# The S5 back rotation: from VectorE into extra matmuls and GpSimd products

**Profile.** One profiled execution on the slowest core, in us unless ns is written; L12 is line 12 of the kernel. 1 busy time (PEld: TensorE's weight loads), 2 busy tenths in 40 slices (PEclk: granted clock), 3 DMA queues, 4 the chain that ended last, 5 costly groups with the idle time before them and its releaser, 6 DMA issues.

```text
span 1875.6 us, 28993 instructions
## 1 busy us (share of the span) xinstructions
PE 1730.1 (92%) x11690; PEld 1587.5 (85%) x11696; DVE 1155.8 (62%) x1422; ACT 794.9 (42%) x958; POOL 225.4 (12%) x301
## 2 busy tenths in 40 slices
PE   2799899989998999899999778999999999889998
PEld 2788799977987999789988677999989999779997
DVE  6778777787666444656656673655555556545554
ACT  1546333335444334443434534443353435444442
POOL 2100100000000000089607100000000000300000
PEclk9999899999998999899999768999999999789999
DMA  9863678774634555365553301655545555315652
GB/s 311 296 210 128 226 268 312 268 247 141 219 113 157 179 188 189 115 191 170 189 178 120 106 23 46 207 179 183 177 156 181 178 187 171 113 54 193 200 177 93
DMA packets 221351, 330.10 MB, mean 176 GB/s; under 512 B 6265, under 2 KB 183002, under 8 KB 221282
## 3 DMA queue, kind: packets, MB, share of 16 engines
q1 hardware_dynamic: 205896, 276.85, 44.6%
q0 software_dynamic: 14832, 52.12, 8.1%
q10 hardware_dynamic: 554, 0.17, 0.0%
HBM read 328.03 MB, written 1.09 MB: 175 GB/s over the span
## 4 chain that ended last, share of the span: by engine, by line
PE 77%; DVE 13%; ACT 4%; DMA 3%; issue 2%; SPq 0%; POOL 0%; ACTq 0%; DVEq 0%; POOLq 0%
PE bank L1933 38%; PE bank L1977 22%; PE bank L1965 5%; PE bank L1946 3%; DMA s_late<-in_w_ada 3%; DVE s_late L1422 2%; DVE s_wL L1405 2%; ACT s_wH L1011 2%; PE bank L2090 1%; PE bank L2082 1%; PE bank L2081 1%; DVE s_small L1706 1%; DVE s_mix L545 1%; PE bank L2025 1%; PE bank L448 0%
## 5 line engine op out<-in xcount | busy, mean ns | idle before, releaser
L1405 DVE TENSOR_TENSOR s_wL<-s_raw,s_wH 128x2048 fp32r<-128x2048 f32 x254 | 586.6, 2313 | 350.5 <-ACT s_wH L1011 349.4
L1933 PE MATMUL bank<-s_hH,s_wH 128*128 128x256 f32 x2240 | 643.7, 287 | 12.7 <-DVE s_hL L1452 5.5
L1933 PE MATMUL bank<-s_hL,s_wH 128*128 128x256 f32 x2240 | 639.7, 286 | 0.0
L1933 PE MATMUL bank<-s_hH,s_wL 128*128 128x256 f32 x2240 | 639.6, 286 | 0.0
L1011 ACT ACTIVATE s_wH<-s_raw 128x2048 fp32r<-128x2048 f32 x254 | 483.9, 1906 | 174.8 <-PE bank L1977 145.3
L1933 PEld LDWEIGHTS bank<-s_hH,s_wH 128*128 128x128 f32 x2240 | 435.4, 194 | 18.1 <-issue 15.1
L1933 PEld LDWEIGHTS bank<-s_hL,s_wH 128*128 128x128 f32 x2240 | 435.7, 195 | 2.5 <-issue 0.2
L1933 PEld LDWEIGHTS bank<-s_hH,s_wL 128*128 128x128 f32 x2240 | 435.3, 194 | 0.0
L1977 PE MATMUL bank<-s_wH,s_aH 128*128 128x512 f32 x480 | 188.1, 392 | 0.0
L1977 PE MATMUL bank<-s_wL,s_aH 128*128 128x512 f32 x480 | 187.7, 391 | 0.0
L1977 PE MATMUL bank<-s_wH,s_aL 128*128 128x512 f32 x480 | 187.0, 390 | 0.0
(11 more groups left out here) (438 smaller groups left out, 2257.9 us busy)
## 6 DMA issues: line engine op xcount, KB each, us to landing
s_raw<-in_w_ffn_in SPq DMA_DIRECT2D x44, 1024.0 KB, 5.1
s_raw<-in_ffn_w_gate SPq DMA_DIRECT2D x44, 1024.0 KB, 5.1
s_raw<-in_ffn_w_up SPq DMA_DIRECT2D x44, 1024.0 KB, 5.1
s_raw<-in_ffn_w_down SPq DMA_DIRECT2D x44, 1024.0 KB, 5.0
s_late<-in_w_ada POOLq DMA_DIRECT2D x20, 2048.0 KB, 9.8
s_raw<-in_w_ffn_out SPq DMA_DIRECT2D x22, 1024.0 KB, 5.0
s_raw<-in_w_in_ab SPq DMA_DIRECT2D x12, 1024.0 KB, 9.5
s_raw<-in_w_in_cd SPq DMA_DIRECT2D x12, 1024.0 KB, 7.7
```

The lines of the kernel that those rows point to most:

```text
L1405: TTn(wL[:, slot, :], raw[:, slot, :], wH[:, slot, :].bitcast(F32), ALU.subtract).then_inc(lo_ready, 1)
L1933: last = mm(dst[:, ft * T:ft * T + T], w, h[:, k, :], start=(k == 0 and i == 0), stop=(k == KC - 1 and i == 2))
```

**Old kernel.**

| what | value |
|---|---|
| median of 3 runs | 1874.28 us (1871.76 to 1877.59) |
| the profiled execution's own time | 1877.59 us |
| its span in the trace | 1875.6 us |
| TensorE busy (matmul) | 1730.1 us, 92% |
| VectorE busy | 1155.8 us, 62% |
| ScalarE busy | 794.9 us, 42% |
| GpSimd busy | 225.4 us, 12% |
| chain that ended last, by engine | PE 77%, DVE 13%, ACT 4%, DMA 3% |

**Computes.**

```python
def _s5_mixer(u, ...):
    ...
    drive_re = jnp.einsum('bsgi,gpi->sbgp', uf, bb_re)
    drive_im = jnp.einsum('bsgi,gpi->sbgp', uf, bb_im)
    ...
    _, _, h_re, h_im = lax.associative_scan(
        _complex_affine_combine, (dec_re, dec_im, drive_re, drive_im), axis=0)
    y = (jnp.einsum('gip,sbgp->bsgi', c_re.astype(f32), h_re)
         - jnp.einsum('gip,sbgp->bsgi', c_im.astype(f32), h_im)
         + d_skip.astype(f32) * uf)
    y = y.reshape(bsz, s, S5_WIDTH)
    gate = jax.nn.gelu(y) @ w_glu.astype(f32) + b_glu.astype(f32)
    return (y * jax.nn.sigmoid(gate)).astype(u.dtype)
```

**Change tried.**

- VectorE no longer turns a half's scanned states z back. It writes two products of the second scan, w = (z1*c5, -z1*s5), and GpSimd writes the two of the first scan, p = (z0*c5, z0*s5). TensorE sums them by linearity: four state matmuls per tile in place of two.
- The local (ML) matmuls are issued per tile, within the half, behind the waits for that half's products; before, those of both halves came ahead of these waits.
- GpSimd clears SD and ML in two instructions ahead of the loads of the readout matrix; before, twelve clears came after those loads, behind a wait for the row factors of the feed-forward f1a.
- The row sums of f1a are issued after its first weight unit, as in the other feed-forwards of that kind; before, after its second.

```diff
--- before.py
+++ after.py
@@ -424,20 +424,18 @@
                                   uR[:, 8 * h + n, :], start=True, stop=True)
                 last.then_inc(ev("s5_drive"), 1)
             transposed("o_even", nat, 4)
-            pe.wait_ge(ev("y_read"), 2)
+            pe.wait_ge(ev("ssd_done"), 1)
             pe.wait_ge(ev("local_ready"), 1)
             for h in range(2):
-                for i in range(8):
-                    mm(bank[h][:, CHUNKS * i:CHUNKS * i + CHUNKS], ML[:, 8 * h + i, :], uR[:, 8 * h + i, :], start=(i == 0),
-                       stop=False, skip_group_check=True)
-            for h in range(2):
-                pe.wait_ge(ev("s5_states"), h + 1)
+                pe.wait_ge(ev("s5_mine"), h + 1)
+                pe.wait_ge(ev("s5_lower"), h + 1)
                 for i in range(8):
                     n, at = 8 * h + i, CHUNKS * i
                     back = slice(CHUNKS * i, CHUNKS * i + CHUNKS - 1)
-                    for ri in range(2):
-                        last = mm(bank[h][:, at + 1:at + CHUNKS], SO[:, ri, n, :], s5a[h][:, ri, back], start=False,
-                                  stop=(ri == 1), skip_group_check=True)
+                    mm(bank[h][:, at:at + CHUNKS], ML[:, n, :], uR[:, n, :], start=True, stop=False)
+                    for k, (ri, z) in enumerate(((0, s5p[h][:, 0, back]), (0, s5d[h][:, 1, back]),
+                                                 (1, s5p[h][:, 1, back]), (1, s5d[h][:, 0, back]))):
+                        last = mm(bank[h][:, at + 1:at + CHUNKS], SO[:, ri, n, :], z, start=False, stop=(k == 3))
                 last.then_inc(ev("s5_out"), 1)
             pe.wait_ge(ev("gelu_done"), 4)
             pe.wait_ge(ev("glu_in"), 16)
@@ -589,8 +587,7 @@
                 y = nat[:, tt, 0:512]
                 heads = lambda z: z.rearrange("p (h d) -> p h d", d=HD)
                 step(TTn(heads(y), heads(xsn[:, tt, :]), dsk.unsqueeze(2).to_broadcast([P, 8, HD]), ALU.mult))
-                TTn(y, y, bank[tt][:], ALU.add).then_inc(ev("y_read"), 1)
-                dve.wait_ge(ev("y_read"), tt + 1)
+                step(TTn(y, y, bank[tt][:], ALU.add))
                 step(TTn(y, y, zn[:, tt, :], ALU.mult))
                 step(TTn(xdt[:, tt, :], y, y, ALU.mult))
             dve.reduce_sum(hstat[:, 0, 0:4], xdt.rearrange("p a (g d) -> p (a g) d", g=2), AX.X).then_inc(ev("ssd_var"), 1)
@@ -615,15 +612,10 @@
                 step(TTn(w[:, 1, :], re, s5, ALU.mult))
                 TTn(z[:, 0, :], z[:, 0, :], w[:, 0, :], ALU.add)
                 step(TTn(z[:, 1, :], z[:, 1, :], w[:, 1, :], ALU.subtract))
-                dve.tensor_tensor_scan(z[:, 0, :], mag, z[:, 0, :], 0.0, ALU.mult, ALU.add)
+                dve.tensor_tensor_scan(z[:, 0, :], mag, z[:, 0, :], 0.0, ALU.mult, ALU.add).then_inc(ev("s5_lo"), 1)
                 step(dve.tensor_tensor_scan(z[:, 1, :], mag, z[:, 1, :], 0.0, ALU.mult, ALU.add))
-                p = s5p[h]
-                TTn(w[:, 0, :], z[:, 1, :], s5, ALU.mult)
-                TTn(w[:, 1, :], z[:, 0, :], s5, ALU.mult)
-                TTn(p[:, 0, :], z[:, 0, :], c5, ALU.mult)
-                step(TTn(p[:, 1, :], z[:, 1, :], c5, ALU.mult))
-                TTn(z[:, 0, :], p[:, 0, :], w[:, 0, :], ALU.subtract)
-                TTn(z[:, 1, :], p[:, 1, :], w[:, 1, :], ALU.add).then_inc(ev("s5_states"), 1)
+                TTn(w[:, 0, :], z[:, 1, :], c5, ALU.mult)
+                STT(w[:, 1, :], z[:, 1, :], -1.0, s5, ALU.mult, ALU.mult).then_inc(ev("s5_mine"), 1)
             transposed("o_even", lambda c: cols[:, C_SSDN + c:C_SSDN + c + 1], groups=2, direct=True)
             for h in range(2):
                 dve.wait_ge(ev("s5_out"), h + 1)
@@ -889,6 +881,8 @@
             load(bbin[:, 0], a["s5_b_re_2"][0].rearrange("(n g) p i -> (g p) n i", g=2), ev("s5_in"))
             load(bbin[:, 1], a["s5_b_im_2"][0].rearrange("(n g) p i -> (g p) n i", g=2), ev("s5_in"))
             pool.memset(Cpad[:], 0.0).then_inc(ev("cpad_zero"), 1)
+            step(pool.memset(SD, 0.0))
+            step(pool.memset(ML, 0.0))
             pool.wait_ge(ev("cpad_zero"), 1)
             for ri, c in enumerate(("s5_c_re_2", "s5_c_im_2")):
                 for g in range(8):
@@ -904,11 +898,6 @@
                 step(pool.tensor_tensor(tmp[1], u[1], w[0], ALU.mult))
                 step(pool.tensor_tensor(dst[1], tmp[0], tmp[1], ALU.add))
 
-            pool.wait_ge(row_ready, RMS["f1a"] + 1)
-            for n in range(0, 16, 4):
-                step(pool.memset(SD[:, 0, n:n + 4, :], 0.0))
-                step(pool.memset(SD[:, 1, n:n + 4, :], 0.0))
-                step(pool.memset(ML[:, n:n + 4, :], 0.0))
             for q in range(4):
                 r = slice(32 * q, 32 * q + 32)
                 step(pool.tensor_copy(idq[r, :], ident[r, r]))
@@ -986,6 +975,13 @@
 
             pool.wait_ge(ev("ssd_done"), 1)
             load(wglu, a["s5_w_glu_2"][0].rearrange("(k p) n -> p k n", p=P), ev("glu_in"))
+            for h in range(2):
+                pool.wait_ge(ev("s5_lo"), h + 1)
+                if h:
+                    pool.wait_ge(ev("s5_lower"), h)
+                pool.tensor_tensor(s5p[h], s5a[h][:, 0, :].unsqueeze(1).to_broadcast([P, 2, 512]),
+                                   turn5[:, :, 512 * h:512 * h + 512], ALU.mult).then_inc(ev("s5_lower"), 1)
+
             pool.wait_ge(nat_ready, 2 * TR["f2a"] + 2)
             pool.dma_start(bias[:, 0:8, :], toep_tile(20, 8)).then_inc(toep_in, 16)
             load(wpool, a["pool_w_2"][0].rearrange("g i o -> i g o"), ev("pool_in"))
@@ -2245,11 +2241,9 @@
             def ffn(name, with_ada=False):
                 n0, f = START[name], 11 * FFN[name]
                 cols_unit(n0 % RING, n0, bank[4], name)
-                if name in RFFN and name != "f1a":
+                if name in RFFN:
                     row_bc(name)
                 cols_unit((n0 + 1) % RING, n0 + 1, bank[5])
-                if name == "f1a":
-                    row_bc(name)
                 for b in range(4):
                     mm(bank[b][:], zeros[:, 0:128], zeros[:, 128:640], start=True, stop=False, skip_group_check=True)
```

**Forecast.** The prediction took S5, where nothing overlaps, as the bound, with TensorE's clock deciding: 1874.3 + 16 (passes at half clock) + 1 (side parts), so 1891 us, or 1875 at full clock. It predicted 1890 us, range 1873 to 1895.

**After the run.** Run time went up by 0.94%.

The changed kernel takes 1890.92 us (median of 4 runs, 1890.25 to 1894.41) against 1873.03 us before (4 runs, 1871.76 to 1877.59): a ratio of 1.0094, 95% interval 1.0075 to 1.0112. The profiled execution of before happens to be the slowest of its runs (1877.59 us), so the 12.5 us between the two spans (1888.1 and 1875.6 us) understates the change; stretches of the two traces are compared instead.

What follows compares the result with a forecast made beforehand.

Steps and rivals of the forecast that it cites:

- The bet on the clock: S5 part: half clock likelier (about 0.6), passes ending 16 us later; at full clock, nothing gained or lost.
- The price of the passes: TensorE in S5: 160 passes take 34.7 us at half clock, 18.7 us at full clock (0.117 us each).
- The start of the first half: S5: first half's scans end at 1110.75, GpSimd's product takes 2 to 4 us, TensorE can start near 1113.
- Four VectorE operations per half fewer: S5: four of VectorE's six turn-back operations per half go, so its last comes about 5 us sooner.
- The side parts: Clears only move; in the first RMS feed-forward, moved row sums trade one wait for another: 0 to 2 us slower.
- The sum: Whole kernel at half clock: 1874.3 + 16 + 1, so 1891 us; at full clock 1875 us.
- The way to the other side: S5: transposes still raise the clock, the passes hold it, and the kernel ends at 1874 us, no slower.

**Why the prediction held.**

The prediction was 1890 us (range 1873 to 1895, slower with a chance of 0.62); the measured time is 1890.92 us, a ratio of 1.0094 (1.0075 to 1.0112).

**Main cause.** TensorE's clock. The change puts 160 small passes (64 or 63 columns each) on the path that sets the end, behind an idle gap of 2.4 us, and TensorE runs all of them at 1.2 GHz: granted clock 0.50 from 1109.9 to 1144.3 us and 34.4 us for the passes. The S5 stretch, from VectorE's first turn of the drive to the output projection, takes 16.9 us more (59.79 against 42.85 us). With six extra 512-column matmuls put into that gap and nothing else changed, the granted clock was 1.00 through the same 160 passes, they took 18.0 us, and the kernel took 1878.66 us. With the local matmuls put back behind the transposes it took 1877.84 us, and that stretch 42.51 us, where the forecast had said that at the full clock nothing is gained or lost in it.

**The bet on the clock.** The forecast took half clock as likelier, because the drive had run 13.9 us without a pause at 0.50 and the clock had risen only after the eight transposes and the local matmuls had followed on. That reading held, though it was a bet at 0.6 and not a derivation: the pause that it counted on, 1 to 2 us, was 2.43 us. The Trainium skill, page "TensorE: Matmul & The Clock Gate", section "Part 1: The HAM clock gate", says that the throttled state is the default and that activity releases it. The trace agrees for the transposes followed at once by more passes and for the 512-column filler, and differs for small passes alone: 34.4 us of them without a gap left the clock at 0.50. What sets these passes apart was not tried: their few columns, the weight load with each of them, or something else stays open. Behind the filler, with the clock already at 1.00, the same passes left it there through all their 18.0 us.

**The price of the passes.** Forecast at half clock 34.7 us for 160 passes at 0.217 us; measured 34.4.

**The start of the first half.** The passes come in two halves, each behind its products. For the first, the forecast had TensorE start 8.4 us after VectorE's first turn (1113 against 1104.56); it measured 9.7 (1109.93 against 1100.19). This term was too small by 1.3 us. The forecast priced GpSimd's product at 2 to 4 us, and it took 3.17; it left out what that does to VectorE. VectorE's first product began 1.06 us into GpSimd's and took 2.65 us, where the product of the same shape takes 0.69 us with GpSimd idle, in the kernel before. Its second product ended at 1109.67, and TensorE started 0.26 us later.

**Four VectorE operations per half fewer.** The forecast had VectorE's last operation come about 5 us sooner. It ended 18.9 us after the first turn (1119.07 against 1100.19), where it had been 20.0 (1124.57 against 1104.56): 1.1 us sooner. This step failed; the product beside GpSimd's took 2 us more in each half. Beyond the later start of the first half this cost nothing here: the passes of a half take longer than VectorE's products, so VectorE sits idle 6.63 and then 13.96 us ahead of the two copies of the results.

**The side parts.** For the moved clears and row sums the forecast was 0 to 2 us slower; with these two alone the kernel took 1874.49 against 1873.85 us, a ratio of 1.0002 (0.9993 to 1.0012), no difference that can be measured. The row sums wait 3.67 us for the squares, and the 2.41 us wait for the silu is gone. With all of the change but these two the kernel took 1892.37 us, a ratio of 1.0106 (1.0087 to 1.0126), so the whole loss lies there.

**The sum.** That the total came within 1 us is partly luck. The S5 stretch lost 16.9 us where 16 were forecast; the 1 us for the side parts was not to be seen; and the sum started from 1874.3 us, where the kernel before measured 1873.0 in the end. These misses of about 1 us offset one another in part.

**The way to the other side.** Should the transposes still raise the clock and the passes hold it, the forecast said 1874 to 1875 us. The two kernels that reached the full clock took longer: 1877.84 us with the local matmuls put back, 1878.66 us with the filler. Of the second, 3.1 us are the filler's own delay (the passes start 12.8 us after VectorE's first turn, without it 9.7). Of the first, 1.7 us lie behind the S5 stretch in its one trace, where the output projection starts at half clock (0.53 over 3.5 us). The rest is not explained.

**What to carry to other kernels.**

Before moving work to TensorE in a stretch where it is mostly waiting, read the granted clock there, see which work brought it there and whether the change leaves that work in place, and price the new work at either clock: these passes cost 0.215 us at half clock and 0.115 at full. Work that fills a gap may look hidden and still be what brings the clock up; with the 32 local passes moved away from behind the transposes, the 128 state passes cost 0.215 us each, and 0.115 with them put back. Where such a gap can't be filled with useful work, filler can pay: six useless matmuls took 13.3 us off the stretch. Even so neither repair beat the kernel before: 1877.84 and 1878.66 us against 1873.85.

**What the runs showed of the hardware beyond what was expected.**

A VectorE product of two operands in SBUF was held up while a GpSimd product ran: 2.65 us in place of 0.69, ending 0.54 us after GpSimd's (1109.06 against 1108.52), in both halves (2.654 and 2.662 us):

```profile
L617 DVE TENSOR_TENSOR s_mix<-s_mix,s_late x2: 2654/2658/2662, 1106.4 to 1115.8; 128x512 f32<-128x512 f32 x2
```

The Trainium skill, page "SBUF — State Buffer", section "SBUF: two separate sides", says that GpSimd and VectorE share a pair of ports under an exclusive lock, and that a VectorE operation with two SBUF inputs is blocked while a GpSimd operation that reads SBUF holds it. The trace agrees, with these numbers. GpSimd's product may hold a wait of its own: it began at 1105.35, 1.03 us before VectorE's scan ended (1106.38), and the scan took its usual 1.20 us. No run has this product without the scan beside it, so how much of its 3.17 us is work stays open.
